# One memory plan for attention and Fourier stage, and gate weights kept as bf16

**Trace summary.** How to read it: one execution, slowest core, us unless ns; L and a number is a source line. 1 busy time by engine, 2 the same in 40 slices (tenths; PEclk the granted TensorE clock), 3 DMA queues, 4 the chain that set the end, 5 groups by cost and what they waited for, 6 DMA issues and landing times.

```text
span 4697.3 us, 57245 instructions; the slowest of 8 cores (4657.5 to 4697.3 us)
## 1 busy us (share of the span) xinstructions
PE 4175.9 (89%) x18527; PEld 1858.0 (40%) x18904; DVE 2547.9 (54%) x3805; ACT 1390.1 (30%) x2082; POOL 364.0 (8%) x556
## 2 busy tenths in 40 slices
PE   3678998968869899999956999799999999999997
PEld 0233443423324344434422444344444444444443
DVE  3477444746636667666613644666662247776212
ACT  2211223221138788888611111111110011111000
POOL 0000000000001111111100000000000000000000
PEclk9899998989989999999988999899999999999998
DMA  7786357978579999999737679655556776665455
GB/s 182 181 193 122 88 116 144 185 163 173 125 159 166 179 176 173 187 174 165 143 112 199 160 190 237 147 90 86 86 88 142 162 144 131 135 129 96 89 107 135
DMA packets 687408, 688.10 MB, mean 146 GB/s; under 512 B 476816, under 2 KB 517904, under 8 KB 684560
## 3 DMA queue, kind: packets, MB, share of 16 engines
q1 hardware_dynamic: 614544, 424.34, 35.9%
q0 software_dynamic: 72576, 260.08, 34.4%
HBM read 717.84 MB, written 113.25 MB: 177 GB/s over the span
## 4 chain that ended last, share of the span: by engine, by line
PE 72%; SPq 8%; DMA 7%; DVE 7%; issue 4%; ACT 2%; DVEq 0%; another core or an unknown queue 0%; ACTq 0%; POOL 0%; POOLq 0%
PE ps L1392 22%; PE ps L309 15%; PE ps L1414 13%; PE ps L817 5%; PE ps L794 4%; PE ps L1355 3%; SPq L1035 3%; DMA b_x<-xT 3%; PE ps L1368 3%; SPq L1019 2%; PE ps L806 2%; PE ps L1130 1%; PE ps L1360 1%; PE ps L327 1%; DMA e_x<-xT 1%
## 5 line engine op out<-in xcount | busy, mean ns | idle before, releaser
L1392 PE MATMUL ps<-e_h,e_c 128*128 128x512 bf16 x3449 | 769.7, 379 | 3.7
L309 PE MATMUL ps<-b_h,b_c 128*128 128x512 bf16 x2977 | 698.9, 390 | 65.9 <-ACT b_tx L396 46.0
L1414 PE MATMUL ps<-e_a,e_w 128*128 128x512 bf16 x2760 | 605.2, 379 | 2.9
L1392 PEld LDWEIGHTS ps<-e_h,e_c 128*128 128x128 bf16 x3520 | 344.5, 98 | 415.6 <-issue 0.5
L794 PE MATMUL ps<-c_k,c_q 128*128 128x512 bf16 x1506 | 427.0, 384 | 72.3 <-ACT c_pb L879 26.8
L309 PEld LDWEIGHTS ps<-b_h,b_c 128*128 128x128 bf16 x3040 | 303.1, 100 | 448.1 <-issue 111.8
L907 DVE SCALAR_TENSOR_TENSOR c_pa<-c_pb,c_ss,c_pa 128x2048 bf16<-128x2048 bf16 x192 | 446.5, 2357 | 10.1 <-DVE c_ss L903 0.2
L1414 PEld LDWEIGHTS ps<-e_a,e_w 128*128 128x128 bf16 x2816 | 275.5, 98 | 332.2
L879 ACT ACTIVATE c_pb<-ps 128x1536 bf16<-128x1536 f32 (+1 forms) x288 | 375.2, 1306 | 88.8 <-PE ps L794 51.8
L879 ACT ACTIVATE c_pa<-ps 128x1536 bf16<-128x1536 f32 (+1 forms) x288 | 374.0, 1306 | 78.4 <-PE ps L794 41.4
L817 PE MATMUL ps<-c_at,c_v 128*128 128x512 bf16 x1503 | 386.6, 382 | 10.7 <-DMA c_at<-c_pa 8.9
(11 more groups left out here) (144 smaller groups left out, 3915.1 us busy)
## 6 DMA issues: line engine op xcount, KB each, us to landing
e_w<-w_gu POOLq DMA_DIRECT2D x176, 512.0 KB, 7.2
b_w<-w_z POOLq DMA_DIRECT2D x136, 512.0 KB, 9.7
b_x<-xT SPq DMA_DIRECT2D x128, 512.0 KB, 7.4
e_w<-w_dn POOLq DMA_DIRECT2D x64, 512.0 KB, 7.5
c_gw<-w_z POOLq DMA_DIRECT2D x32, 512.0 KB, 6.9
e_w<-w_o POOLq DMA_DIRECT2D x32, 512.0 KB, 7.9
e_x<-xT SPq DMA_DIRECT2D x64, 256.0 KB, 7.7
x_scr<-e_x SPq DMA_DIRECT2D x64, 256.0 KB, 7.1
```

The costliest lines, as they stand in the source:

```text
L309: ins = e.matmul(pb[use % 6][:], lhsT=lhs(k), rhs=hop[HOP[P]][:, c, k, :], start=first and k == 0, stop=k == 7, skip_group_check=True)
L1392: ins = e.matmul(bank((hf, ff, b))[:], lhsT=lhs[:, k, :], rhs=h_ops[:, c, k, :], start=first and k == 0, stop=k == 7, skip_group_check=True)
L1414: ins = e.matmul(bank(('d', hf, dc, j))[:], lhsT=wslot(key)[:, ff % 16, :], rhs=aT[:, ff, j * 512:(j + 1) * 512], start=ff == 0, stop=ff = ...
```

**Timings so far.**

| what | us |
|---|---|
| median of three runs (4706.91 to 5359.54) | 4983.31 |
| the profiled execution's own time | 4699.18 |
| its span on the slowest core (core 6) | 4697.3 |
| TensorE matmuls busy (89%) | 4175.9 |
| VectorE busy (54%) | 2547.9 |
| ScalarE busy (30%) | 1390.1 |
| GpSimd busy (8%) | 364.0 |

**Task.**

```python
def reference(x, g_mix, w_in, ..., g_final):
    h = rmsnorm(x, g_mix)
    z = h @ w_in                 # 2048 -> q 1536 | k 1536 | v 1536 | f 512 | gate_a 2048 | gate_f 2048
    q, k = partial_rope(q), partial_rope(k)
    # 6 heads: softmax(q1 k1) - lam * softmax(q2 k2), times v
    o = diff_attention(q, k, v, lam)
    o = rmsnorm(o, g_subln) * (1.0 - LAMBDA_INIT)
    branch_a = o.reshape(b, s, 1536) @ w_attn_branch
    # real part of the 2-D DFT over (positions, 128 group channels)
    branch_f = fourier_mix(f).reshape(b, s, 512) @ w_four_branch
    merged = sigmoid(gate_a) * branch_a + sigmoid(gate_f) * branch_f
    x = x + merged @ w_out
    h2 = rmsnorm(x, g_ffn)
    x = x + (silu(h2 @ w_gate) * (h2 @ w_up)) @ w_down
    return rmsnorm(x, g_final)   # x: (4, 4096, 2048) float32
```

**Change tried.** The Fourier stage is merged into the attention stage: both have one memory plan that also fits the stages around them, and the waits for whole stages are replaced by waits for single signals. Late in the projections the SyncE queue already issues the loads of k, q, the constants and h1 for attention. The cosine and sine tables (8 MB in four parts) and f are loaded in the last three items and behind them. The Fourier products have four PSUM banks instead of six, begin behind the last score step, and run one unit ahead of their channel products; their result and the last item's output go straight into the tiles that the branch products read, not through DRAM. The gate weights that the projections load and cast are stored once as bf16 (32 stores of 512 KB), and attention reads these. The four gate products behind the last item are spread over the items before.

```diff
 # projections
-    hop = [sp_.take(f"h{i}", [128, 7, 8, 512], BF16) for i in range(2)]
+    hop = [sp_.take(f"h{1 - i}", [128, 7, 8, 512], BF16) for i in range(2)][::-1]
...
+                        if loads[n - 6][1] >= 36:
+                            w.wait_ge(*w_out[n % 6].when(n - 6))
...
+            if u['kind2'] == 'g':
+                for n, m in zip(u['w'], u['m']):
+                    w.wait_ge(*w_in[n % 6].when(n))
+                    e.dma_start(out=g.gw_scr[m - 36], in_=wr[n % 6][:]).then_inc(*w_out[n % 6].mark(n))
...
+            if i == last_key + 2:
+                for n in range(entries[last_key]['out'][1] - 3, entries[last_key]['out'][1] + 1):
+                    w.wait_ge(*stored[n % 4].when(n))
...
+                g.attention_preload(e, w)
 # attention, plan
-    want = [6] + [2] * 23
-    for x in range(8):
-        want[1 + (x * 23) // 8] += 1
-    rest = 64 - sum(want)
+    want = [6] + [2] * 22 + [0]
+    for x in range(14):
+        want[1 + (x * 22) // 14] += 1
 # attention, TensorE
-        for s in g.stage_a_done:
+        for s in (g.a_evicted, g.a_summed, g.a_logs):
             w.wait_ge(*s.end())
...
         w.wait_ge(*exped.end())
+        position(0)
+        position(1)
+        sum_squares(N - 2)
+        channel(0)
+        position(2)
+        channel(1)
+        position(3)
+        channel(2)
         for s in range(24):
-            if s == SS_SLOT:
-                sum_squares(N - 2)
             for a in slots[N][s]:
                 atom(a)
-        w.wait_ge(*inv.when('ln', N - 2))
+        channel(3)
+        position(4)
+        position(5)
+        channel(4)
         sum_squares(N - 1)
+        position(6)
+        channel(5)
+        position(7)
+        channel(6)
+        channel(7)
 # attention, GpSimd
-        for s in g.stage_a_done:
-            w.wait_ge(*s.end())
+        w.wait_ge(*g.a_formed.end())
+        w.wait_ge(*g.a_summed.when(*g.a_last_rope))
+        for j in range(6):
+            w.wait_ge(*g.a_w_out[j].end())
...
-            e.dma_start(out=gw[m % 2][:], in_=g.w_z[36 + m]).then_inc(*gw_in[m % 2].mark(m))
+            e.dma_start(out=gw[m % 2][:], in_=g.gw_scr[m]).then_inc(*gw_in[m % 2].mark(m))
 # attention, SyncE queue (k, q, constants and h1 moved into preload())
     def sp(e, w):
-        for s in g.stage_a_done:
+        for s in g.stage_a_done + g.stage_a_stored:
             w.wait_ge(*s.end())
...
         load_v(0, 0)
         load_v(0, 1)
-        load_q(1)
+        load_q(e, w, 1)
...
+            if i == N - 3 and s in (2, 8):
+                w.wait_ge(*scored.when(6 * 16 * 5 - 1))
+                c0 = 0 if s == 2 else 8
+                e.dma_start(out=fsb[:, c0:c0 + 8, :], in_=g.f_scr[...]).then_inc(*f_in.mark(c0))
+            if i == N - 2 and s == 19:
+                w.wait_ge(*gated.end())
+                load_table(0, 0)
+            if i == N - 1 and s == 7:
+                load_table(0, 1)
...
         transpose(G - 1)
+        w.wait_ge(*valued.when(N - 2, 1))
+        load_table(1, 0)
+        load_table(1, 1)
+        store(N - 2)
 # ScalarE, Fourier
-                e.copy(out=yst[u % 2][:, im, :], in_=py[im][:]).then_inc(*ycopy.mark(u, im))
+                e.copy(out=y_all[:, 2 * rb + im, q, :], in_=py[im][:]).then_inc(*ycopy.mark(u, im))
 # channel
     def pe(e, w):
-        for s in g.stage_d_done:
-            w.wait_ge(*s.end())
+        w.wait_ge(*g.d_half.end())
+        w.wait_ge(*g.d_folded.end())
...
+            elif n < 2:
+                w.wait_ge(*g.c_valued.end())
+            else:
+                w.wait_ge(*g.d_chan.end())
+                w.wait_ge(*g.d_pos.end())
+                w.wait_ge(*g.c_normed.end())
             e.dma_start(out=wr[n % 6][:, 0:kn, :], in_=src).then_inc(*w_in[n % 6].mark(n))
...
+        w.wait_ge(*g.c_valued.end())
+        w.wait_ge(*g.d_pos.when(3, 1, 1))
+        w.wait_ge(*g.c_o_out.end())
         load_gates(0)
         for tb in range(4):
-            e.dma_start(out=on_all[:, tb, :, :], in_=g.oT_scr[tb]).then_inc(*on_in[tb].mark('o'))
-            e.dma_start(out=y_all[:, tb, :, :], in_=g.yT_scr[tb]).then_inc(*on_in[tb].mark('y'))
+            nk = 12 if tb < 3 else 10
+            e.dma_start(out=on_all[:, tb, 0:nk, :], in_=g.oT_scr[tb, :, 0:nk, :]).then_inc(*on_in[tb].mark('o'))
```

More of the change, by code:

```diff
@@ L27 @@
 K1 = 1024
+CST = 212832 - 1024 - 8 * K1
 BASE = 16512
@@ L228, in projection_stage @@
     stored = [dsig(f"stored{j}") for j in range(4)]
+    w_out = [dsig(f"w_out{j}") for j in range(6)]
     cst_set = sig("cst_set")
@@ L241, in projection_stage @@
     g.stage_a_done = [squared, sq_sum, r_act, r_inv, formed, combined, product, summed, copied,
-                      evicted, tab_in, cst_in] + h1_out + x_in + w_in + stored
+                      evicted, tab_in, cst_in] + h1_out + x_in + w_in + w_out
+    g.a_w_out = w_out
+    g.stage_a_stored = stored
+    g.a_evicted, g.a_summed, g.a_logs, g.a_formed = evicted, summed, r_act, formed
+    last_rope = max(u['i'] for u in entries if u['kind'] == 'u' and u['rope'])
+    last_key = max(u['i'] for u in entries if u['kind'] == 'u' and u['kind2'] == 'k')
+    g.a_last_rope = (last_rope, 'r7')
     def bank_free(use):
@@ L647, in sp @@
                 e.dma_start(out=dst, in_=src).then_inc(*stored[n % 4].mark(n))
+            if i == last_key + 2:
+                for n in range(entries[last_key]['out'][1] - 3, entries[last_key]['out'][1] + 1):
+                    w.wait_ge(*stored[n % 4].when(n))
+                for j in range(2):
+                    w.wait_ge(*h1_out[j].end())
+                w.wait_ge(*formed.end())
+                w.wait_ge(*sq_sum.end())
+                w.wait_ge(*product.when(last_use[2], 6))
+                w.wait_ge(*summed.when(*g.a_last_rope))
+                g.attention_preload(e, w)
     return pe, act, dve, pool, sp
@@ L699, in attention_stage @@
     slots, side, before = attention_plan()
[L700 to L723, removed]
+    def at(name, off, shape, dt):
+        return nc.alloc_sbuf_tensor_at("c_" + name, shape, dt, offset=BASE + off)
+    h1 = at("h1", 0, [128, 16, 2, 512], BF16)
@@ new lines, in attention_stage @@
+    vh = [at(f"v{j}", (32 + 8 * j) * K1, [128, 32, 128], BF16) for j in range(2)]
+    kT = [at(f"k{i}", (170, 178, 48, 56)[i] * K1, [128, S_FULL], BF16) for i in range(4)]
+    aT = [at(f"at{i}", (64, 128)[i] * K1, [128, 32, 512], BF16) for i in range(2)]
+    p2 = at("pb", 96 * K1, [128, S_FULL], BF16)
+    p1 = [at(f"pa{i}", (104 + 8 * i) * K1, [128, S_FULL], BF16) for i in range(3)]
+    go = [at(f"go{i}", (160 + 2 * i) * K1, [128, 512], F32) for i in range(2)]
+    oo = at("oo", 164 * K1, [128, 2, 512], F32)
@@ new lines, in attention_stage @@
+    rstd = at("rstd", 168 * K1, [128, 512], F32)
+    gw = [at(f"gw{i}", (186 + 4 * i) * K1, [128, 16, 128], BF16) for i in range(2)]
+    qh = [at(f"q{i}", (194 + 2 * i) * K1, [128, 2, 512], BF16) for i in range(2)]
+    eye = at("eye", 198 * K1, [128, 128], F32)
+    ones = at("ones", 198 * K1 + 512, [128, 128], BF16)
+    RB = CST + 1024
+    dg = [at(f"dg{i}", RB + i * K1, [128, 4, 128], BF16) for i in range(3)]
+    sq = at("sq", RB + 3 * K1, [128, 2, 512], BF16)
+    on = at("on", RB + 5 * K1, [128, 2, 512], BF16)
@@ new lines, in attention_stage @@
+    lam_in = at("lam", RB + 3 * K1, [128, 4, 128], F32)
+    lam_w = at("lamw", RB + 5 * K1, [128, 2, 128], F32)
+    sums = [at(f"sm{i}", RB + 7 * K1 + 32 * i, [128, 2, 4], F32) for i in range(2)]
+    small = [at(f"ss{i}", RB + 7 * K1 + 64 + 32 * i, [128, 8], F32) for i in range(2)]
+    lam_s = at("lams", RB + 7 * K1 + 128, [128, 8], F32)
+    gsb = at("gs", RB + 7 * K1 + 160, [128, 2], F32)
+    gss = at("gss", RB + 7 * K1 + 192, [128, 2], F32)
+    tab = [[at(f"t{i}{v}", (64 * i + 16 * v) * K1, [128, 16, 512], BF16) for v in range(2)] for i in range(2)]
@@ L724, in attention_stage @@
+    fsb = at("f", 170 * K1, [128, 16, 512], BF16)
+    a2 = [at(f"a{i}", (96 + 4 * i) * K1, [128, 2, 512], F32) for i in range(2)]
+    X = [at(f"x{i}", (186 + 4 * i) * K1, [128, 4, 512], BF16) for i in range(2)]
+    cdf = at("cdf", 160 * K1, [128, 4, 128], F32)
+    cdb = at("cd", 162 * K1, [128, 4, 128], BF16)
+    g.on_all = at("on_all", 0, [128, 4, 12, 512], BF16)
+    g.y_all = at("y_all", 48 * K1, [128, 4, 4, 512], BF16)
+    on_all, y_all = g.on_all, g.y_all
     score_bank = [g.ps[:, 0:3, :].rearrange("p a b -> p (a b)"), g.ps[:, 3:6, :].rearrange("p a b -> p (a b)")]
@@ L727, in attention_stage @@
     SS_SLOT = 8
+    pab = [pb[0], pb[1], pb[3], pb[4]]
+    py = [pb[5], pb[2]]
     k_in = [dsig(f"k_in{i}") for i in range(4)]
@@ L752, in attention_stage @@
     diag = sig("diag")
-    g.stage_c_done = [c_set, lam_exp, scored, exped, ratio, mixed, valued, gated, gcopied, copied, sqd, ss_mm, inv,
-                      normed, diag, h1_in, o_out, c_in] + k_in + q_in + v_in + tr[0] + tr[1] + tr[2] + gw_in + g_out
+    f_in = dsig("f_in")
+    cd_in = dsig("cd_in")
```

(151 more changed lines are left out.)

165 lines of the change are left out of this document (33 added, 132 removed).

**Predicted.** TensorE was taken to bound the kernel, its matmuls filling 191.6 of 200 us inside attention. The terms sum to 91.6 us, with some 8 us for the clock about 100 us off 4699: 4600 us, 8 times in 10 between 4555 and 4655.

**After the run.** The kernel now needs 2.7% less time.

The changed kernel took 4579.43, 4582.42 and 4583.07 us, the kernel before 4706.91 and 4709.25 us; the ratio is 0.9731, with a 95% interval from 0.9703 to 0.976, so it is faster by 2.7%.

The account below looks back on a forecast made before the run.

Parts of the forecast that it names:

- waits for q and h1 at the first border, less what comes back: First border: TensorE's waits of 20.6 us for q and 13.3 us for h1 go; about 8 us return through the v load.
- wait for the cosine table at the second border: Second border: TensorE's wait of 24.6 us for the cosine table goes, as the table is now in place.
- waits for the folds: Second border: 18.8 us of waits for the folds go, since the channel products trail by a unit.
- wait for the branch inputs, less what comes back: Second border: the 44.3 us wait for branch inputs goes, but 18 us return, as they are issued late from DRAM.
- gate weights as bf16, in attention: Inside attention: halved gate weight reads save perhaps 5 of the 26.8 us that scores wait for ScalarE.
- tables and f among the transposes: Last three items of attention: 10 MB, 55 us of transfer among the transposes, cost 6 us.
- stores in the projections: Projections: the 32 stores cost perhaps 3 us.
- the clock does not fall: After the removed waits: the clock does not fall, worth some 8 us more.
- The strongest way to a slower kernel: Table loads hold up softmax transposes on their queue and bf16 stores starve gate projections' weight loads, 60 us each: 4720 us.

**Why the prediction came out as it did.**

The kernel became 2.7% faster (ratio 0.9731, 0.9703 to 0.976), from 4707 to 4580 us. The forecast was 4600 us, about 100 us below the 4699 us of the profiled execution; the measured fall was 119.1 us by the traces' medians and 127 us by the times, and the measured time lies in the forecast's range. That the total came near is in part luck: its terms missed in both directions. The forecast counted from 4699 us and not from the 4983.31 us of the table, against which 4600 us would have been 7.7% less, and nothing like that was there to be had.

| term of the forecast's sum | forecast, us | measured, us |
|---|---|---|
| waits for q and h1 at the first border, less what comes back | 33.9 - 8 | 20.2 with these loads put back |
| wait for the cosine table at the second border | 24.6 | 36.7 with tables and product order put back |
| waits for the folds | 18.8 | 12.4, by subtraction |
| wait for the branch inputs, less what comes back | 44.3 - 18 | 30.7 with these loads put back |
| gate weights as bf16, in attention | 5 | 26.2 |
| tables and f among the transposes | -6 | -4.1 and -7.3 |
| stores in the projections | -3 | -20.5 |
| the clock does not fall | 8 | about 15, part of the rows above |

**Main cause, the second border.** From the last score to the first branch product the kernel before took 180.1 us and the changed one 82.8 us. With that border alone put back as it was (loads behind, products in the old order, branch inputs last) this stretch rose by 79.8 us to 162.6 us and the kernel took 4649 to 4675 us. Early tables and reordered products were 36.7 us of it, early branch inputs 30.7 us; 12.4 us are left for the channel products that trail by a unit. 13.8 us more of the 97.3 are four gate products that moved into attention, and 3.7 us are not accounted for. The forecast's terms for this border sum to 69.7 us; without the moved products it gave 83.5 us.

**The step that failed there: giving back 18 us of the 44.3 us wait for branch inputs.** The forecast reasoned that they are issued only behind the fourth unit and the value products, with the tables' transfers ahead of them. None of it came back. In order of time on the SyncE queue of the changed kernel:

```profile
2320.92 4.79 SPq L1202 DMA_DIRECT2D c_t<-dft_s  x2
...
2359.80 3.45 SPq L1751 DMA_DIRECT2D c_on_all<-oT_scr  x4
```

They are issued at 2359.8 to 2362.6 us and land up to 24.9 us later, by 2387.5 us at the latest. TensorE comes to the first branch product at 2391.8 us, since four Fourier units of 7.07 us and their channel products stand between. The tables were issued 35 us ahead, and the DMA engines stood idle from 2340 to 2358 us, so no table was in the way. The forecast should have set the time to landing against the 34 us of products behind the issue. In the trace of before, the attention outputs took 30.3 us from issue to landing (median of four) and a unit 7.07 us, so by the rows of before, too, almost nothing was to come back. The margin is about 4 us on this core, and at least 0.8 to 6 us on the others: slower inputs would show at once.

**Two sizes were wrong by 17 to 21 us each and cancelled.** The forecast gave the bf16 gate weights 5 us inside attention, and charged their 32 stores 3 us; the first was a guess from the 26.8 us that scores wait for ScalarE, the second had no row behind it. With the gate weights alone as before, attention took 26.2 us longer and the projections 20.5 us less, and the kernel 4571 and 4593 us: the bf16 store is a wash. Inside attention the float32 reads kept the DMA engines at 0.97 instead of 0.91 (one core), TensorE's waits were 20 us longer (medians over the cores), and its matmuls of over 450 ns (379 ns is the usual duration) cost some 8 us more beyond that duration (an estimate from the traces). On one core the longer wait was for ScalarE (55.2 against 36.3 us), which itself was busy for as long but waited 68.2 instead of 47.9 us for tiles that VectorE had to mix and DMA had to transpose; VectorE in turn waited longer for its gate results to be stored by DMA (65.8 against 43.6 us). On another core it was the wait for the transposes themselves (20.2 us against none). That the first is one chain is read from these waits and not shown by a run.

In the projections the DMA share rose from 0.67 and 0.77 to 0.95 while the gate products ran (690 to 830 us, one core). The forecast missed a new wait too: a weight's slot is free only when the store out of it has landed, 6.9 to 12.9 us in the median of a core. When stores of the same size came out of a tile that no weight load waits for, the projections ended 11 us earlier, of the 20.5 us that all stores cost; the cores scatter by more, so how the cost divides between this wait and the traffic is not shown. The Trainium skill (DMA: Bandwidth & Descriptors, Issuing engines are not separate DMA queues) says that transfers started by the scalar, sync or gpsimd engine run on the same 16 DMA engines and interleave. The trace agrees: with those stores on the SyncE queue the weight loads of the GpSimd queue landed after 13.3 instead of 9.9 us (one core).

**The first border: near in size, with a wrong reason.** The forecast took away 33.9 us of waits for q and h1 and gave 8 us back, since the v load would still hold the SyncE queue for 32.4 us. The two waits did go, but the v load held the queue for 12.9 to 17.0 us only, and the first softmax transposes came 22 to 27 us behind the last projection product instead of 50 to 54 us. Other waits in the 130 us behind that product grew from 6 to 10 us (medians). The gap before the first score fell by 18.1 us; with the loads of q, k and h1 put back, gap and score stretch were 20.2 us longer, and the v load took 26 to 27 us again. So the v load was long with those loads issued right ahead of it and short without. By the span of the whole kernel this border was worth less, 3.7 us, as the projections ended earlier in that run; this stays open.

**The clock term was too small.** From the first score to the first SwiGLU product the matmuls that took over 450 ns (379 ns is the usual duration) cost 32.4 us beyond that duration before and 17.2 us now (estimates from the traces, medians over the cores): about 15 us in place of 8. They are no further gain; they stand in the stretches above.

**The tables among the transposes cost 6 us in the forecast** and 4.1 to 7.3 us in the runs that moved them out, both less than the scatter of that stretch. The score stretch fell by 23.2 us: 26.2 us by the gate weights and 7.1 us by the first border, less 13.8 us of moved products and about 6 us for the tables. That leaves some 9 us to no run. The traces show where time went: TensorE's waits for transposed softmax tiles were 7.4 to 18.6 us per core before, 3.0 to 20.2 us with the gate weights as before, and at most 2.3 us in the changed kernel.

The strongest way to a slower kernel (table loads holding up the transposes, stores starving the weight loads, 60 us each) had both mechanisms, at about a tenth and a third of their price.

**What to carry to other kernels.**

At a border between stages, cut the traces of all cores at the same instructions and compare the stretches: in the changed kernel the border's stretch was the same within 0.1 us on all cores, while the stage before it scattered by 33 us (in the kernel before, by 14 us at the border). Weigh each early load by two numbers that the rows give, its time to landing and the work that now stands between its issue and its use; what is left over is the wait, and here it was nothing. A transfer's length read in one order of issue need not hold in another: on the slowest core the v load went from 32.4 to 15.9 us when the loads ahead of it moved. Before adding a store to save a later load, look at the DMA share of the very stretch that gets it and at who then waits for the buffer that it reads: one store of 512 KB per weight cost about as much in one stage as the halved read brought in the other.

**What the runs showed of the hardware.**

Reading the gate weights as bf16 instead of float32 took the DMA share in attention from 0.97 to 0.91 (one core) and 26 us off a stretch of 974 us, though on that core no wait of TensorE for a transfer was longer than 5.3 us. Eight transposing loads held the SyncE queue for 30 to 32 us right behind the loads of q, k and h1 (26 to 27 us in the run that put these back), and for 13 to 17 us when those had been issued earlier. Granted clock: in the kernel before it was 0.60 from 2456 to 2503 us, where TensorE sat idle for 39.8 us, which means that part of the stretch was at the lower of the two levels (1.2 GHz); with that idle time gone, the changed kernel shows 1.00 in 2358 to 2392 us, with branch products of 379 ns from the first. From the first branch product to the first SwiGLU product some 24 matmuls per core took over 450 ns before and 8 in the changed kernel; with only the branch inputs loaded late again it was 17. So closing the wait also took away slow matmuls behind it.
